# Mean squares of the first three row tiles from the transposed rows instead of from row copies

## The chip, the cores and the metric

One Trainium2 chip, all eight cores. Each core runs the same program on its own share; no core waits for another. The time of a run is that of the slowest core, in microseconds (us).

## The reference, cut to what matters

The reference is one step of a hybrid layer: RMSNorm of x, one input projection to seven groups (retention q, k, v, g and differential attention q, k, v), two kinds of attention, an output projection, and an MLP, for 2048 prompt rows and 32 decode rows. What the change touches is the first norm:

```python
def rms_normalize(x, eps):
    xf = x.astype(jnp.float32)
    return xf * lax.rsqrt(jnp.mean(xf * xf, axis=-1, keepdims=True) + eps)
...
h = rmsnorm(x, norm_mix_pre)
z = h @ w_in
```

The kernel multiplies x by the weights with the gains folded in, and puts the factor `rstd` of each row on the result afterwards. So it needs the mean square of each row of 1024 numbers by the time the first projection leaves its bank.

## The kernel before, in words

A core projects row tiles of 128 rows: its two own tiles, called a and z, the 14 tiles of other cores' rows, whose keys and values it needs, and 32 decode rows. A tile's rows come transposed (`x`, 128 partitions by 8 blocks of 128 rows, line 488). ScalarE rounds them to a high part (`rows_high`, line 738), VectorE takes the rest as a low part (`rows_low`, line 937). The weights come in blocks of 1024x512 (DKB, DVB, DQ, RK, RV, RQ, RG), each in four quarters, and are split the same way: `split_hi` on ScalarE (line 247), `split_lo` on VectorE (line 261). A projection is 24 matmuls, three for each of the 8 blocks (`project`, line 1231).

The work goes by slots: in slot s each engine walks through its own list, written out by hand, and what it does in a slot is in program order on that engine. The first projections are (a, DKB), (z, DKB), (tile 0, DKB), (a, DVB), (z, DVB). Behind the projection of slot s TensorE transposes the rotated output of slot s - 1 (`after`, line 1264). Before that VectorE makes the cosine and sine terms (`terms`, lines 943 and 950), which needs `rstd`, and GpSimd adds them (`rotate`, line 671). The decode rows are projected from the raw weights in small matmuls between the large ones (`dec_pieces`, line 1212). A quarter's `split_lo` waits for these.

The mean squares come from a second copy of the rows, not transposed (`x_rows`, 128 rows by 1024, line 494), one load of 512 KB for each tile, into two buffers by turns. `row_mean` (lines 729 to 734) waits for it, squares it on ScalarE with a running sum and scales the sum to `meansq`; GpSimd raises that to the power -1/2 (`power`, line 642). The order of tiles is a, z, tile 0, the decode rows, then the others. `row_mean(0)` and `row_mean(1)` stand on ScalarE ahead of slot 0, `row_mean(2)` in slot 2 and `row_mean(3)` in slot 3.

In slot 0 ScalarE and VectorE also make the high and low parts of tile 0 (`rows_high(2)`, `rows_low(2)`). In slot 2 ScalarE splits the first half of block DVB, behind `row_mean(2)`, and in slot 3 the other half. All loads are issued from one queue, SP, in the order of lines 536 to 556. The load of rows m waits until the sum of rows m - 2 is done.

Of the kernel before, what the change touches and what calls it, by code (L numbers as in the profile page):

```python
# [7 lines left out]
ALU = mybir.AluOpType  # L8
# [54 lines left out]
class Schedule:  # L63
# [4 lines left out]
    def __init__(self):  # L68
# [38 lines left out]
        self.round_at.setdefault(0, []).append(2)  # L107

# [163 lines left out]
def mixing(nc, sch, g, ffn):  # L272
# [125 lines left out]
    s_hi, s_lo = sem("rows_hi"), sem("rows_lo")  # L398
    s_z, s_rope, s_rot, s_kg = sem("projected"), sem("rope_terms"), sem("rotated"), sem("k_scaled")
# [81 lines left out]
    with nc.Block() as block:  # L481
        @block.sync
        def _(sp):
# [6 lines left out]
            def load_rows(m):  # L490
                t = sch.mean_tile[m]
                if m >= 2:
                    sp.wait_ge(s_ss, m - 1)
                sp.dma_start(row[m % 2][:], g["xdr_d"] if t == DEC_TILE else g["xr_d"][t]).then_inc(s_row[m % 2], 16)
# [46 lines left out]
            load_rows(0)  # L541
# [3 lines left out]
            load_rows(1)  # L545
# [4 lines left out]
            load_rows(2)  # L550
# [177 lines left out]
        def _(act):  # L728
            def row_mean(m):
                t = sch.mean_tile[m]  # L730
                act.wait_ge(s_row[m % 2], 16 * (m // 2 + 1))
                nc.scalar.activation(row[m % 2][:], row[m % 2][:], ACT.Square, accum_out=ss[:, t:t + 1]).then_inc(s_ss, 1)
                act.wait_ge(s_ss, m + 1)
                nc.scalar.activation(ms[:, t:t + 1], ss[:, t:t + 1], ACT.Copy, scale=1.0 / D, bias=NORM_EPS).then_inc(s_ms, 1)
# [121 lines left out]
            rows_high(0)  # L856
            act.wait_ge(s_gains, 16)
            g["split_hi"](act, DKB)
            rows_high(1)
            row_mean(0)  # L860
            row_mean(1)
            for s in range(NU):
# [25 lines left out]
                for v in sch.round_at.get(s, []):  # L888
                    rows_high(v)
                if s in sch.mean_at:  # L890
                    row_mean(sch.mean_at[s])
# [40 lines left out]
        def _(dve):  # L932
            steps = Chain(sem("dve_steps"))

            def rows_low(v):
                dve.wait_ge(s_hi, v + 1)
                nc.vector.tensor_tensor(out=x_lo[v % 3][:], in0=x_raw[v % 3][:], in1=x_hi[v % 3][:].bitcast(F32),  # L937
# [193 lines left out]
            rows_low(0)  # L1131
            g["split_lo"](dve, DKB)
            rows_low(1)
            for s in range(NU):
# [16 lines left out]
                for v in sch.round_at.get(s, []):  # L1151
                    rows_low(v)
                if (wb := att_block(a, JOIN)) is not None:
# [47 lines left out]
        def _(pe):  # L1201
# [39 lines left out]
            def dec_bank_free(b):  # L1241
# [6 lines left out]
                if b == RG:  # L1248
                    pe.wait_ge(s_exp, 2 * UNITS * B)

# [192 lines left out]
            for s in range(NU):  # L1443
# [6 lines left out]
                if s < NU:  # L1450
                    project(s)
                if s == 0:
# [467 lines left out]
```

## Time and profile before

| | us |
|---|---|
| median of three timed runs | 807.05 (806.92 to 807.32) |
| profiled execution | 805.85 |
| its span on the slowest core, core 4 | 804.3 |
| spans of the eight cores | 801.0 to 804.3 |
| TensorE matmul busy on core 4 | 763.3, 95% |
| VectorE busy | 390.1, 49% |
| ScalarE busy | 328.3, 41% |
| GpSimd busy | 171.0, 21% |

The span runs from the first to the last instruction of a core. Busy time of an engine is the time in which it had at least one instruction; matmuls are pipelined, and their ends are modelled. A timeline row gives the start in us, the length in us, the engine, the line of the kernel, the operation with its output and inputs, the shape and the count of merged instructions, and in square brackets how long the engine had been idle before, and what released it. Lines of rows are those of the kernel before.

### The profile page before, as it was taken

How to read it: one execution, taken by the hardware profiler on the slowest of the kernel's cores; microseconds unless marked ns; L12 is line 12 of the kernel's file. 1: busy time of each engine (PE TensorE's matmuls, PEld its weight loads, DVE VectorE, ACT ScalarE, POOL GpSimd, SP SyncE). 2: the span in 40 equal slices, each digit the busy share in tenths (PEclk: the TensorE clock that was granted, in tenths of full speed). 3: DMA queues.
4: the chain of work that ended last, by engine and by line, in shares of the span. 5: the costliest groups of instructions: out<-in, count | busy, mean ns of one | idle time of the engine just before them, and what ended most of it. 6: DMA issues, size and time to landing. Idle time of an engine off the chain costs nothing.

```text
span 804.3 us, 15751 instructions; the slowest of 8 cores (801.0 to 804.3 us)
## 1 busy us (share of the span) xinstructions
PE 763.3 (95%) x5165; PEld 647.0 (80%) x5165; DVE 390.1 (49%) x708; ACT 328.3 (41%) x700; POOL 171.0 (21%) x202
## 2 busy tenths in 40 slices
PE   4899999999999799999999999999879899999994
PEld 3677777777777578888788887888879899999994
DVE  3464332323435644545435454554575777844423
ACT  5443333333524433433334242545671564553420
POOL 0211201111211141223312233022242233200000
PEclk9999999999999899999999999999979999999997
DMA  8999988887679265244145123055543355456501
GB/s 248 257 278 299 256 242 256 240 261 236 191 167 236 63 149 116 59 110 85 45 115 110 45 71 118 10 193 172 162 175 106 116 200 197 148 182 209 189 23 53
DMA packets 64588, 128.43 MB, mean 160 GB/s; under 512 B 7552, under 2 KB 36096, under 8 KB 62336
## 3 DMA queue, kind: packets, MB, share of 16 engines
q1 hardware_dynamic: 64512, 127.43, 55.1%
q8 instruction: 46, 0.75, 0.4%
q14 instruction: 30, 0.25, 0.1%
HBM read 112.06 MB, written 15.35 MB: 158 GB/s over the span
## 4 chain that ended last, share of the span: by engine, by line
PE 87%; DMA 5%; DVE 2%; issue 1%; ACT 1%; SPq 1%; POOL 1%; POOLq 0%; DVEq 0%; ACTq 0%
PE bank L1231 45%; PE bank L1533 13%; PE bank L1794 11%; PE bank L1325 4%; DMA x_rows<-xr 3%; PE bank L1296 3%; PE bank L1312 2%; DMA k_lo<-k_lo_scratch 2%; PE bank L1274 2%; PE bank L1212 1%; PE bank L1264 1%; PE bank L1343 1%; PE bank L1367 1%; DVE w_lo L261 1%; SPq L228 1%
## 5 line engine op out<-in xcount | busy, mean ns | idle before, releaser
L1231 PE MATMUL bank<-w_hi,rows_hi 128*128 128x512 f32 x560 | 228.0, 407 | 1.9 <-DVE w_lo L261 1.8
L1231 PE MATMUL bank<-w_hi,rows_lo 128*128 128x512 f32 x560 | 220.6, 394 | 0.0
L1231 PE MATMUL bank<-w_lo,rows_hi 128*128 128x512 f32 x560 | 220.0, 393 | 0.0
L1231 PEld LDWEIGHTS bank<-w_hi,rows_hi 128*128 128x128 f32 x560 | 106.4, 190 | 33.4 <-issue 13.4
L1231 PEld LDWEIGHTS bank<-w_hi,rows_lo 128*128 128x128 f32 x560 | 106.1, 190 | 23.4
L1231 PEld LDWEIGHTS bank<-w_lo,rows_hi 128*128 128x128 f32 x560 | 106.5, 190 | 20.0
L671 POOL TENSOR_TENSOR rotated<-cos_term,sin_term 128x512 f32<-128x512 f32 x36 | 47.1, 1309 | 306.6 <-DVE sin_term L950 306.6
L261 DVE SCALAR_TENSOR_TENSOR w_lo<-w_raw,gains,w_hi 128x512 fp32r<-128x512 f32 x120 | 83.1, 758 | 36.8 <-ACT w_hi L247 29.5
L1533 PE MATMUL bank<-cols_hi,w_hi 128*128 128x260 f32 x320 | 92.5, 289 | 6.1 <-POOL cols_lo L1611 2.9
L1533 PE MATMUL bank<-cols_hi,w_lo 128*128 128x260 f32 x320 | 91.4, 286 | 0.0
L1533 PE MATMUL bank<-cols_lo,w_hi 128*128 128x260 f32 x320 | 91.3, 285 | 0.0
L805 ACT ACTIVATE probsT<-bank 128x512 f32<-128x512 f32 (+1 forms) x32 | 18.7, 584 | 148.0 <-PE bank L1312 148.0
L247 ACT ACTIVATE w_hi<-w_raw,gains 128x512 fp32r<-128x512 f32 x120 | 75.5, 714 | 3.7 <-DMA w_raw<-wblk 3.7
L1794 PE MATMUL bank<-hidden_hi,w_lo 128*128 128x260 f32 x256 | 72.3, 283 | 0.0
L1794 PE MATMUL bank<-hidden_hi,w_hi 128*128 128x260 f32 x256 | 72.3, 282 | 0.0
L1794 PE MATMUL bank<-hidden_lo,w_hi 128*128 128x260 f32 x256 | 72.1, 282 | 0.0
L1533 PEld LDWEIGHTS bank<-cols_hi,w_hi 128*128 128x128 f32 x320 | 61.3, 191 | 8.0 <-issue 8.0
L258 DVE TENSOR_TENSOR w_lo<-w_raw,w_hi 128x1024 fp32r<-128x1024 f32 x40 | 46.5, 1220 | 43.2 <-ACT w_hi L247 43.2
L1533 PEld LDWEIGHTS bank<-cols_hi,w_lo 128*128 128x128 f32 x320 | 61.3, 192 | 0.0
L1533 PEld LDWEIGHTS bank<-cols_lo,w_hi 128*128 128x128 f32 x320 | 61.2, 191 | 0.0
L796 ACT ACTIVATE probs<-bank,minus_maxima 128x512 f32<-128x512 f32 (+1 forms) x80 | 46.4, 595 | 32.3 <-DVE minus_maxima L995 32.3
L937 DVE TENSOR_TENSOR rows_lo<-x,rows_hi 128x1024 fp32r<-128x1024 f32 x32 | 40.2, 1256 | 37.8 <-ACT rows_hi L738 37.8
(202 smaller groups left out, 1060.0 us busy)
## 6 DMA issues: line engine op xcount, KB each, us to landing
w_raw<-wblk SPq DMA_DIRECT2D x100, 512.0 KB, 8.3
x<-xt SPq DMA_DIRECT2D x32, 512.0 KB, 4.8
x_rows<-xr SPq DMA_DIRECT2D x16, 512.0 KB, 9.4
cache_kT<-kct SPq DMA_DIRECT2D x8, 1024.0 KB, 9.3
cache_v<-vct SPq DMA_DIRECT2D x8, 1024.0 KB, 9.3
k_hi_scratch<-kT_hi_out SPq DMA_DIRECT2D x16, 256.0 KB, 4.9
k_lo_scratch<-kT_lo_out SPq DMA_DIRECT2D x16, 256.0 KB, 5.4
v_scratch<-v SPq DMA_DIRECT2D x16, 256.0 KB, 5.8
```

Source lines behind the costliest of these rows:

```text
L247: last = nc.scalar.activation(w_hi[i][:, c], w_raw[i][:, c], ACT.Copy, scale=1.0 if gain is None else gain)
L258: last = nc.vector.tensor_tensor(out=w_lo[i][:, c], in0=w_raw[i][:, c], in1=w_hi[i][:, c].bitcast(F32), op=ALU.subtract)
L261: last = nc.vector.scalar_tensor_tensor(out=w_lo[i][:, c], in0=w_raw[i][:, c], scalar=gain, in1=w_hi[i][:, c].bitcast(F32), op0=ALU.mult, ...
L671: nc.gpsimd.tensor_tensor(out=rn[nr % 3][:], in0=t1[nr % 2][:], in1=t2[nr % 2][:], op=ALU.add).then_inc(s_rot, 1)
L796: last = nc.scalar.activation(p[w % 2][:, c, b * N + c0:b * N + c1], SB[c][:, c0:c1], ACT.Exp, bias=nm[w % 2][:, c, b:b + 1], accum_out=l[ ...
L805: nc.scalar.activation(aT[x % 2][:, 0:n], T[:, 0:n], ACT.Copy).then_inc(s_aev, 1)
L937: nc.vector.tensor_tensor(out=x_lo[v % 3][:], in0=x_raw[v % 3][:], in1=x_hi[v % 3][:].bitcast(F32), op=ALU.subtract).then_inc(s_lo, 1)
L1231: last = nc.tensor.matmul(Z[n % 2][:], x[:, k, :], w[:, k * N:(k + 1) * N], start=(k == 0 and q == 0), stop=(k == KT - 1 and q == 2))
L1296: last = nc.tensor.matmul(SB[c][:, 0:n], l_[rows, j * P:(j + 1) * P], m[rows, b * N:b * N + n], start=(q == 0), stop=(q == 2))
L1325: last = nc.tensor.matmul(O[:, 0:HD], aT[x % 2][:, n * P:(n + 1) * P], vh[:, k * HD:(k + 1) * HD], start=(k == 0), stop=(b == B - 1 and n ...
L1533: last = nc.tensor.matmul(out[:, 0:COLS], w, r, start=(start and q == 0), stop=(stop and q == 2))
L1794: last = nc.tensor.matmul(PB[(FT + d) % WIDE][:, 0:COLS], w, r, start=(k == 0 and q == 0), stop=(k == FT - 1 and q == 2))
```

## The change

The three loads of `x_rows` for tiles a, z and 0 are gone. In their place:

- ScalarE squares the transposed rows (`row_squares`), 128x1024, into the buffer that held the row copy, behind `rows_high` of the same tile.
- VectorE folds the squares from 1024 to 512 to 256 columns (`folded`), behind `rows_low`. `rows_low` of these tiles now also waits for the squares, since the buffer that they read is loaded anew once the rows have been used.
- TensorE sums over the partitions with two matmuls of 128x128 squares by a column of ones into one column of a bank (`sum_squares`): those of tiles a and z between the projections of slots 0 and 1, that of tile 0 behind the projection of slot 1.
- ScalarE scales from the bank to `meansq`, at the places where `row_mean` stood.

The buffers for the remaining row loads stay the same; the decode rows' load now waits for the second sum.

```diff
--- before.py
+++ after.py
@@ -106,6 +106,7 @@
             self.round_at.setdefault(min(max(at + 2, first - 2), first - 1), []).append(v)
         self.round_at.setdefault(0, []).append(2)
 
+
         self.mean_tile = [a, z, 0, DEC_TILE, *prev[1:]]
         self.mean_no = {t: m for m, t in enumerate(self.mean_tile)}
         self.mean_at[2], self.mean_at[3] = 2, 3
@@ -396,6 +397,8 @@
     s_rt = [sem(f"rope_loaded{i}") for i in range(3)]
     s_ss, s_ms, s_rs, s_rv = (sem(n) for n in ("sumsq", "meansq", "rstd", "rstd_valid"))
     s_hi, s_lo = sem("rows_hi"), sem("rows_lo")
+    s_sx, s_fold = sem("row_squares"), sem("row_squares_folded")
+    SQ, OWN_SUMS = [bank[3], bank[7], bank[3]], 3
     s_z, s_rope, s_rot, s_kg = sem("projected"), sem("rope_terms"), sem("rotated"), sem("k_scaled")
     s_pv, s_st, s_S = sem("plain_copied"), sem("state_terms"), sem("state_set")
     s_tr, s_tev, s_tlo = sem("turned"), sem("turned_copied"), sem("turned_lo")
@@ -489,8 +492,7 @@
 
             def load_rows(m):
                 t = sch.mean_tile[m]
-                if m >= 2:
-                    sp.wait_ge(s_ss, m - 1)
+                sp.wait_ge(s_ss, m - 1)
                 sp.dma_start(row[m % 2][:], g["xdr_d"] if t == DEC_TILE else g["xr_d"][t]).then_inc(s_row[m % 2], 16)
 
             def load_rope(v):
@@ -538,16 +540,13 @@
             sp.dma_start(xdg[:], g["xd_d"].rearrange("p (k n) -> p k n", k=KT)).then_inc(s_xd, 16)
             g["load_weights"](sp, DKB)
             load_x(1)
-            load_rows(0)
             sp.dma_start(g["tabs"][:], g["tabs_d"]).then_inc(s_const, 16)
             load_rope(0)
             sp.dma_start(ident[:], g["ident_d"]).then_inc(s_const, 16)
-            load_rows(1)
             load_x(2)
             load_rope(1)
             load_rope(2)
             g["load_weights"](sp, DVB)
-            load_rows(2)
             sp.dma_start(droped[:], g["rope_d"][DEC_TILE]).then_inc(s_droped, 16)
             sp.dma_start(pick[:], g["pick_d"]).then_inc(s_more, 16)
             sp.dma_start(subw[:], g["subln_d"].to_broadcast([P, HD])).then_inc(s_more, 16)
@@ -728,10 +727,17 @@
         def _(act):
             def row_mean(m):
                 t = sch.mean_tile[m]
-                act.wait_ge(s_row[m % 2], 16 * (m // 2 + 1))
-                nc.scalar.activation(row[m % 2][:], row[m % 2][:], ACT.Square, accum_out=ss[:, t:t + 1]).then_inc(s_ss, 1)
+                if m >= OWN_SUMS:
+                    act.wait_ge(s_row[m % 2], 16 * ((m - OWN_SUMS) // 2 + 1))
+                    nc.scalar.activation(row[m % 2][:], row[m % 2][:], ACT.Square, accum_out=ss[:, t:t + 1]).then_inc(s_ss, 1)
                 act.wait_ge(s_ss, m + 1)
-                nc.scalar.activation(ms[:, t:t + 1], ss[:, t:t + 1], ACT.Copy, scale=1.0 / D, bias=NORM_EPS).then_inc(s_ms, 1)
+                nc.scalar.activation(ms[:, t:t + 1], ss[:, t:t + 1] if m >= OWN_SUMS else SQ[m][:, m:m + 1], ACT.Copy,
+                                     scale=1.0 / D, bias=NORM_EPS).then_inc(s_ms, 1)
+
+            def row_squares(m):
+                if m == 2:
+                    act.wait_ge(s_ss, 1)
+                nc.scalar.activation(row[m % 2][:], x_raw[m][:].rearrange("p k n -> p (k n)"), ACT.Square).then_inc(s_sx, 1)
 
             def rows_high(v):
                 act.wait_ge(s_x[v % 3], 16 * (v // 3 + 1))
@@ -854,9 +860,11 @@
                                      TO[:, 0:HEADS * r].rearrange("p (h n) -> p h n", h=HEADS)[:, :, 0:w], ACT.Copy).then_inc(r_ev, 1)
 
             rows_high(0)
+            row_squares(0)
             act.wait_ge(s_gains, 16)
             g["split_hi"](act, DKB)
             rows_high(1)
+            row_squares(1)
             row_mean(0)
             row_mean(1)
             for s in range(NU):
@@ -887,6 +895,8 @@
                     dec_out(b)
                 for v in sch.round_at.get(s, []):
                     rows_high(v)
+                    if v == 2:
+                        row_squares(2)
                 if s in sch.mean_at:
                     row_mean(sch.mean_at[s])
                 if (b := dec_block(s, 1)) is not None:
@@ -932,8 +942,17 @@
         def _(dve):
             steps = Chain(sem("dve_steps"))
 
+            def folded(m):
+
+                r = row[m % 2]
+                dve.wait_ge(s_sx, m + 1)
+                steps(dve, nc.vector.tensor_tensor(out=r[:, 0:512], in0=r[:, 0:512], in1=r[:, 512:1024], op=ALU.add))
+                nc.vector.tensor_tensor(out=r[:, 0:256], in0=r[:, 0:256], in1=r[:, 256:512], op=ALU.add).then_inc(s_fold, 1)
+
             def rows_low(v):
                 dve.wait_ge(s_hi, v + 1)
+                if v < OWN_SUMS:
+                    dve.wait_ge(s_sx, v + 1)
                 nc.vector.tensor_tensor(out=x_lo[v % 3][:], in0=x_raw[v % 3][:], in1=x_hi[v % 3][:].bitcast(F32),
                                         op=ALU.subtract).then_inc(s_lo, 1)
 
@@ -1129,8 +1148,10 @@
             nc.vector.tensor_tensor(out=xdg[:], in0=xdg[:], in1=gains[:, 0:KT].unsqueeze(2).to_broadcast([P, KT, DEC]),
                                     op=ALU.mult).then_inc(s_xdg, 1)
             rows_low(0)
+            folded(0)
             g["split_lo"](dve, DKB)
             rows_low(1)
+            folded(1)
             for s in range(NU):
                 a = s - ATT
                 if s in split_first:
@@ -1150,6 +1171,8 @@
                     factors(w)
                 for v in sch.round_at.get(s, []):
                     rows_low(v)
+                    if v == 2:
+                        folded(2)
                 if (wb := att_block(a, JOIN)) is not None:
                     join(*wb)
                 if (b := dec_block(s, 1)) is not None:
@@ -1248,6 +1271,14 @@
                 if b == RG:
                     pe.wait_ge(s_exp, 2 * UNITS * B)
 
+            def sum_squares(m):
+                pe.wait_ge(s_fold, m + 1)
+                if m == 2:
+                    pe.wait_ge(s_ms, 1)
+                for k in range(2):
+                    last = nc.tensor.matmul(SQ[m][:, m:m + 1], row[m % 2][:, k * P:(k + 1) * P], ones[:, 0:1], start=(k == 0), stop=(k == 1))
+                last.then_inc(s_ss, 1)
+
             def after(n):
                 _, tile, b = sch.proj[n]
                 if n in sch.turn:
@@ -1449,6 +1480,11 @@
                     turn_probs(*wb)
                 if s < NU:
                     project(s)
+                if s == 0:
+                    sum_squares(0)
+                    sum_squares(1)
+                if s == 1:
+                    sum_squares(2)
                 if s == 0:
                     pe.wait_ge(s_const, 16 * 2)
                 if (w := att_unit(a, OUT)) is not None:
```

## Rows read from the trace of the kernel before

**Rows 1.** Cores view: span and mean granted clock of a core.
```profile
core 4: 804.3 us, clock 0.981
...
core 7: 803.8 us, clock 0.977
```

**Rows 2.** Chain of waits of core 4: start, length in us, what.
```profile
19.71 14.77 DMA x_rows<-xr
```

**Rows 3.** Timeline, core 4, ScalarE: start, length, engine, line, operation [idle before].
```profile
6.28 1.06 ACT L738 ACTIVATE rows_hi<-x 128x1024 fp32r<-128x1024 f32 x1
...
22.44 0.20 ACT L734 ACTIVATE meansq<-sumsq 128x1 f32<-128x1 f32 x1
22.69 1.06 ACT L738 ACTIVATE rows_hi<-x 128x1024 fp32r<-128x1024 f32 x1
...
35.92 5.00 ACT L247 ACTIVATE w_hi<-w_raw,gains 128x512 fp32r<-128x512 f32 x8
```

**Rows 4.** Timeline, core 4, TensorE.
```profile
28.08 0.63 PE L1264 MATMUL bank<-ident,rotated 128*128 128x128 f32 x4 [1.12 <-POOL rotated L671]
...
36.49 0.66 PE L1264 MATMUL bank<-ident,rotated 128*128 128x128 f32 x4
38.97 0.47 PE L1231 MATMUL bank<-w_hi,rows_hi 128*128 128x512 f32 x1 [1.83 <-DVE w_lo L261]
...
46.14 0.63 PE L1264 MATMUL bank<-ident,rotated 128*128 128x128 f32 x4
```

**Rows 5.** Windows, core 4: stretch; busy PE, PEld, DVE, ACT, POOL; clock; DMA share, GB/s.
```profile
40.00:41.00 1.00, 1.00 (x4) 0.79 (x3) 1.00 (x3) 1.00 (x3) 0.00 (x0) 0.50 0.93 364
```

**Rows 6.** Timeline, core 7, all engines, by time.
```profile
7.15 1.06 ACT L738 ACTIVATE rows_hi<-x 128x1024 fp32r<-128x1024 f32 x1
...
10.53 1.41 DVE L261 SCALAR_TENSOR_TENSOR w_lo<-w_raw,gains,w_hi 128x512 fp32r<-128x512 f32 x2 [0.99 <-ACT w_hi L247]
...
19.79 1.22 DVE L937 TENSOR_TENSOR rows_lo<-x,rows_hi 128x1024 fp32r<-128x1024 f32 x1
...
26.95 0.63 PE L1264 MATMUL bank<-ident,rotated 128*128 128x128 f32 x4
...
36.33 0.65 PE L1264 MATMUL bank<-ident,rotated 128*128 128x128 f32 x4
...
42.31 0.60 PE L1264 MATMUL bank<-ident,rotated 128*128 128x128 f32 x4
```

**Rows 7.** Windows, cores 7 and 4, behind the wait of 2.0 us ahead of line 1439.
```profile
562.43:563.43 1.00, 1.00 (x5) 1.00 (x6) 1.00 (x6) 0.00 (x0) 0.00 (x0) 0.50 0.99 391
...
565.62:566.62 1.00, 1.00 (x9) 1.00 (x10) 1.00 (x6) 0.27 (x1) 0.00 (x0) 1.00 1.03 397
```

**Rows 8.** Timeline, core 4, VectorE.
```profile
6.22 0.43 DVE L1129 TENSOR_TENSOR dec_rows<-dec_rows,gains 128x256 f32<-128x256 f32 x1 [6.22 <-DMA dec_rows<-xd]
...
10.93 1.41 DVE L261 SCALAR_TENSOR_TENSOR w_lo<-w_raw,gains,w_hi 128x512 fp32r<-128x512 f32 x2 [2.27 <-ACT w_hi L247]
...
19.67 1.22 DVE L937 TENSOR_TENSOR rows_lo<-x,rows_hi 128x1024 fp32r<-128x1024 f32 x1
23.85 1.22 DVE L937 TENSOR_TENSOR rows_lo<-x,rows_hi 128x1024 fp32r<-128x1024 f32 x1 [2.96 <-ACT rows_hi L738]
25.00 0.74 DVE L943 SCALAR_TENSOR_TENSOR cos_term<-bank,rstd,rope 128x512 f32<-128x512 f32 x1
...
29.51 0.69 DVE L987 TENSOR_TENSOR kT_lo_out<-bank,kT_hi_out 128x512 fp32r<-128x512 f32 x1 [0.76 <-ACT kT_hi_out L786]
```

**Rows 9.** Timeline, core 4, VectorE: a pair with a wait between.
```profile
62.04 0.17 DVE L1052 MEMSET dec_q<- 128x128 f32 x1
62.38 2.51 DVE L1057 COPY dec_q<-dec_qT 64x4 f32<-64x4 f32 x8 [0.17 <-DVE dec_q L1052]
```

**Rows 10.** Tile view of `ones`, core 4, TensorE: count, least/median/largest ns.
```profile
L1733 PE MATMUL bank<-ones,out_squares x12: 163/250/271, 589.9 to 791.7; 128*128 128x1 f32 x8, 128*4 128x1 f32 x4
```

**Rows 11.** Timeline, core 4, GpSimd.
```profile
26.67 1.27 POOL L671 TENSOR_TENSOR rotated<-cos_term,sin_term 128x512 f32<-128x512 f32 x1 [2.99 <-DVE sin_term L950]
```

## The prediction

> **What bounds the kernel now.** I read the spans of the eight cores first, then the chain of waits, then the timelines of each engine over the first 50 us, on core 4 (the slowest) and on core 7. In the cores' view the reader is to see that the spans lie close together: 804.3 us on core 4 and 803.8 on core 7 [rows 1]. The profiled execution took 805.85 us, 1.55 over its span; the median of the timed runs is 807.05, 1.2 above it. In the chain of core 4 the only long piece early on that isn't TensorE work is one transfer: the third load of rows, issued at 19.71 us, lands 14.77 us later [rows 2]. ScalarE can't begin the high parts of the second weight block before that, because `row_mean(2)` stands ahead of `split_hi` in its queue; they start at 35.92 [rows 3], and TensorE, finished with the transposes of 36.49, idles 1.83 us before 38.97 [rows 4]. That is the stall which the change removes. What follows it runs at half clock for a while (granted 0.50 at 40 to 41 us [rows 5]).
>
> It isn't every core's stall. I take as mark the third set of transposes, `after(2)`: 46.14 us on core 4 [rows 4], 42.31 on core 7 [rows 6]. From the mark to the end of the span is 758.2 us on core 4 and 761.5 on core 7, which lost some 1.6 us at 562 us, where it ran at half clock after a wait of 2.0 us and core 4 after the same wait didn't [rows 5, 7]. So behind the mark the work is rigid, TensorE bound, and a shift of the mark is a shift of the end. Core 4 is late by 3.8 us at the mark; on core 7 the stall isn't there, and what the change costs there isn't paid for by it.
>
> **The change part by part.** I follow the one path to the mark. Let R be the end of `rows_low(1)` on VectorE: 19.67 + 1.22 = 20.89 on core 4 [rows 8], 19.79 + 1.22 = 21.01 on core 7 [rows 6].
>
> Folding. One `folded` is a 128x512 add and a 128x256 add with a wait between them. The nearest rows are 0.69 for 128x512 and 0.43 for 128x256 [rows 8], and the gap of a chained pair is 0.17 (a fill of 0.17 at 62.04, its follower at 62.38 [rows 9]): 1.29 us until its semaphore. Bounds: 0.96 if neither latency nor gap counts, 1.5 if both adds take longer with two operands from SBUF.
> The Trainium skill, "VectorE: DVE Perf Modes", section "The DRAIN you can't avoid", says that a semaphore between two VectorE operations costs nothing extra. The chained pair in the trace shows 0.17 us between them [rows 9], so I go by the row; by the page each fold would be 0.17 shorter and the path 0.3.
>
> Before R. `row_squares(0)` puts a Square of 128x1024 behind `rows_high(0)`, and `rows_low(0)` now waits for it. ScalarE starts such an operation about 0.96 after the one before and it lasts 1.06, so VectorE starts `rows_low(0)` 2.11 after `rows_high(0)` started, and comes to `split_lo` 1.15 + 0.69 + 0.17 + 0.35 = 2.36 later. On core 4: 6.28 + 2.11 + 2.36 = 10.75, ahead of 10.93, when it begins anyway [rows 3, 8]: no cost, the cover is the wait for the first weights. On core 7 `rows_high(0)` starts at 7.15: 11.62 instead of 10.53 [rows 6]. There the cover is gone, and 1.1 us come on the path, since TensorE starts its first projection straight behind this split. A part comes back, because the first matmuls run at the slow pitch and fewer would: between 0.5 and 1.1, I take 0.75. `row_squares(1)` (ScalarE is done with it by about 18.8) is hidden behind `split_lo`. So R' is 20.9 on core 4 and 21.75 on core 7.
>
> From R to `rows_high(2)`. `folded(1)` 1.29, then `sum_squares(1)` on TensorE, two matmuls at 0.25 each [rows 10], 0.5 with the weight load (0.3 to 0.8), then `meansq` on ScalarE 0.20 [rows 3] and 0.15 for two semaphores: 2.15 us. `rows_high(2)` stands behind both means in ScalarE's queue, so it starts at R' + 2.15: 23.05 on core 4, where it started at 22.69 when its data came [rows 3]. The loads of x that now land some 3 us sooner buy nothing, as this gate opens later. `project(1)` stands behind `sum_squares(1)` on TensorE and starts about 1.3 us later than now; that isn't on the path.
>
> From there to the first transposes. `rows_high(2)` 0.96, `row_squares(2)` 1.06 and 0.09: `rows_low(2)` starts at R' + 4.26. It takes 1.15 to the next operation (23.85 to 25.00), then come the fold's 1.21, then `terms(0)`, 1.67 to the start of `rotated` (25.00 to 26.67), then 1.41 to the transposes (26.67 to 28.08) [rows 4, 8, 11]. Sum: R' + 9.70. It was R + 7.19 on core 4 (28.08); on core 7 it was R + 5.94 (26.95 [rows 6]), bound by TensorE itself. TensorE ends `project(1)` and `sum_squares(2)` at about R' + 7.75, so it idles some 1.95 us ahead of `after(0)` on every core: a new wait, behind which stand `after(0)`, `project(2)` and the small matmuls of the decode rows.
>
> From the first transposes to the mark. `project(2)` with the decode pieces and `after(1)` took 8.41 us on core 4 (28.08 to 36.49 [rows 4]). Then `project(3)` needs the low parts of the second block. ScalarE turns `after(0)`'s output at R' + 10.25, takes `meansq` in 0.2 without waiting for any load, and splits from about R' + 11.1; VectorE's last gate is the decode pieces; the first quarter is there at R' + 14.7, well ahead of R' + 18.1, when TensorE wants it. So the 1.83 are gone, and so is the slow clock behind them: transposes and `project(3)` take 6.0 (5.98 on core 7, 36.33 to 42.31 [rows 6]; the 9.65 of core 4 hold the stall and the clock). The mark is at R' + 9.70 + 8.41 + 6.0 = R' + 24.1.
> Core 4: 45.0, 1.1 sooner than 46.14, span 803.2. Core 7: 45.85, 3.5 later than 42.31, span 807.3 (0.9 of lateness between its sets of transposes, where the second block's last quarter came late, is already given back in this sum).
>
> The other queues. The next load on SP, `load_rows(3)`, waits for the second sum, at about R' + 1.8, 22.7 instead of 23.89; the DQ block stands behind it and comes no later than now. 1.5 MB less are moved, and the later loads find a shorter queue, but behind the mark TensorE waits for none of them. POOL's `power(0)` and `power(1)` are ready by R' + 3.5, before VectorE wants them at R' + 6.6. Nothing else is moved.
>
> The slowest core thus goes from 804.3 to 807.3, the profiled time from 805.85 to 808.9. The median stands 1.2 above: if all of that is common to any run, 810.1; if it is a late load of rows such as core 4's, it falls away, 808.9. I take 809.3, 2.2 us above 807.05.
>
> **The rivals.**
> The new wait of 1.95 us brings the slow clock. For: core 4 after 1.83 idle and core 7 after 2.0 [rows 4, 5, 7]; against: core 4 after the same wait at 563 us kept full clock [rows 7]. Of ten waits of 1.8 to 2.1 us behind dense work on the eight cores (those three and seven more) two were followed by half clock; the waits of 2.1 us at 590 us, behind a stretch of small matmuls, were on all eight. Price: about 3.2 us at half speed, 1.6: 810.9, where it hits one of the two or three slowest cores.
> The additions cost less and just cancel the late core. At the low bounds (0.5 before R', folds 0.33 shorter twice, 0.2 less in the sum) core 7 is at 44.75, span 806.25, profiled time 807.8, and if the 1.2 of the median are late loads the new median is 807.8: no change that can be told.
> Faster. The stall that counts is the late third load: in every run some core has it, and that core sets the time, while on the others the new steps hide in the wait for the first transposes. For: core 4 is the slowest, and the chain goes through the load [rows 1, 2]. Against: on core 7 there is no such wait to hide in. It decides if the transposes come by R' + 6.7 or so, 3.0 us less than in my sum; then the slowest is core 7 at 803.8, time 805.4.
>
> **How the numbers follow.** About 0.2%, 1.6 us, is what can be told from no change. My forecast, 809.3, gets 0.42 (808.7 to 810.3); the slow clock on top 0.21; cancelling within 0.2% 0.25 (805.5 to 808.6); faster 0.12. That is 0.63 slower, 0.25 same, 0.12 faster. The range is 806.2 to 811.8: the slow clock with the upper bounds of fold and sum at the top, most of the cancelling case below.
>
> **What would show it.** Right: no x_rows load ahead of `xdr`; `rows_high(2)` at about 23.0 on core 4; `rows_low(2)` two us after it; a TensorE idle of 1.5 to 2.2 us ahead of the first transposes, put down to `rotated`, on every core; first transposes at 30.6 on core 4 and about 31.4 on core 7; no wait ahead of `project(3)`; the mark at 44.5 to 46.5 on all cores, closer together than now. Wrong: first transposes before 29 us on the typical core, a fold under 1.0 us, or a span that doesn't follow the mark.

## The result, and the profile after

The changed kernel takes 809.78 us (median of 16 runs, 807.38 to 856.96), the kernel before 807.18 in as many runs beside it: a ratio of 1.0028, 95% interval 1.0019 to 1.0038. It is slower, by 2.6 us. The profiled execution took 808.8 us. One thing is needed to read what follows: in many runs of the experiments pairs of cores ran at a mean granted clock of 0.95 or 0.915 instead of 0.98, with either kernel, so the whole times there tell little at 0.25%, and I read stretches of the traces and the mean spans of the undisturbed cores (0.976 or more; ± is the standard error over the runs).

From the page of the kernel after, core 5: the span, the busy times, the chain.

```profile
span 807.3 us, 15785 instructions; the slowest of 8 cores (801.3 to 807.3 us)
...
PE 767.2 (95%) x5177; PEld 652.5 (81%) x5177; DVE 393.2 (49%) x714; ACT 327.4 (41%) x697; POOL 169.2 (21%) x202
...
PE 89%; DVE 3%; DMA 3%; issue 2%; POOL 1%; SPq 1%; ACT 1%; DVEq 0%; POOLq 0%; ACTq 0%
```

The loads of rows have left the chain; before, the page gave them 3% of it, the largest part that wasn't TensorE's (one of them is [rows 2]). TensorE is as busy a share as it was. The early part, core 5, ScalarE's timeline:

```profile
16.99 1.04 ACT L740 ACTIVATE x_rows<-x 128x1024 f32<-128x1024 f32 x1
23.09 0.17 ACT L734 ACTIVATE meansq<-bank 128x1 f32<-128x1 f32 x1 [5.05 <-PE bank L1279]
23.96 0.17 ACT L734 ACTIVATE meansq<-bank 128x1 f32<-128x1 f32 x1 [0.70 <-PE bank L1279]
24.05 1.06 ACT L744 ACTIVATE rows_hi<-x 128x1024 fp32r<-128x1024 f32 x1
25.02 1.04 ACT L740 ACTIVATE x_rows<-x 128x1024 f32<-128x1024 f32 x1
```

VectorE's, from the low part of z (its end, 20.80 + 1.22 = 22.02, is R of the prediction; before: [rows 8]):

```profile
20.80 1.22 DVE L956 TENSOR_TENSOR rows_lo<-x,rows_hi 128x1024 fp32r<-128x1024 f32 x1
21.93 0.68 DVE L949 TENSOR_TENSOR x_rows<-x_rows 128x512 f32<-128x512 f32 x1
22.72 0.43 DVE L950 TENSOR_TENSOR x_rows<-x_rows 128x256 f32<-128x256 f32 x1
26.16 1.23 DVE L956 TENSOR_TENSOR rows_lo<-x,rows_hi 128x1024 fp32r<-128x1024 f32 x1 [3.02 <-ACT x_rows L740]
27.30 0.68 DVE L949 TENSOR_TENSOR x_rows<-x_rows 128x512 f32<-128x512 f32 x1
28.09 0.42 DVE L950 TENSOR_TENSOR x_rows<-x_rows 128x256 f32<-128x256 f32 x1
28.43 0.74 DVE L962 SCALAR_TENSOR_TENSOR cos_term<-bank,rstd,rope 128x512 f32<-128x512 f32 x1
```

TensorE's, the sums and the three sets of transposes (the answers to [rows 4, 6]):

```profile
22.49 0.50 PE L1279 MATMUL bank<-ones,x_rows 128*128 128x1 f32 x4
23.29 0.58 PE L1279 MATMUL bank<-ones,x_rows 128*128 128x1 f32 x4 [0.29 <-DVE x_rows L950]
...
29.27 0.50 PE L1279 MATMUL bank<-ones,x_rows 128*128 128x1 f32 x4
31.51 0.63 PE L1295 MATMUL bank<-ident,rotated 128*128 128x128 f32 x4 [1.75 <-POOL rotated L670]
...
39.80 0.66 PE L1295 MATMUL bank<-ident,rotated 128*128 128x128 f32 x4
40.21 0.48 PE L1254 MATMUL bank<-w_hi,rows_hi 128*128 128x512 f32 x1
...
45.78 0.60 PE L1295 MATMUL bank<-ident,rotated 128*128 128x128 f32 x4
```

The reader is to see the gate: ScalarE sits idle 5.05 us for a sum, and only behind both `meansq` come the high parts of tile 0 (24.05), their squares, the low parts (26.16), the fold, and then the cosine term, for which GpSimd and TensorE wait. TensorE idles 1.75 us ahead of the first transposes. No wait stands ahead of `project(3)` (40.21).

The marks, over the eight cores (first and third set of transposes, counted from R):

| kernel | first set | third set, the mark |
|---|---|---|
| before | R + 5.92 to 7.19 | R + 20.18 to 25.25, mean 21.84 |
| after | R + 9.50 on all eight | R + 23.76 on seven, 25.38 on core 0 |

R itself stands at 21.55 before and 21.61 after, in the mean. So the late core's stall is gone, and the others pay for the new path: +2.1 us in the mean. Core 0 is the one on which the new wait was followed by half clock; its transposes and the windows behind them (stretch; busy PE, PEld, DVE, ACT, POOL; clock; DMA share, GB/s), then core 1's, after the same wait:

```profile
31.91 1.08 PE L1295 MATMUL bank<-ident,rotated 128*128 128x128 f32 x4 [1.70 <-POOL rotated L670]
```
```profile
31.91:35.91 4.00, 4.00 (x13) 3.34 (x14) 0.69 (x1) 2.83 (x6) 2.01 (x3) 0.57 1.00 329
```
```profile
31.06:35.06 4.00, 4.00 (x41) 3.21 (x45) 0.69 (x1) 3.28 (x7) 2.02 (x3) 1.00 0.97 308
```

On core 0 the granted clock is 0.57 over 4 us, on core 1 it is 1.00.

### The profile page after: what moved, and what is told of

Its sections match the earlier page's. It is cut to its first block, busy times and chain, and to the rows that moved or that the text cites. A ratio compares the mean times of both kernels' runs of the same rounds, so it can differ in the third digit from the quotient of the medians.

```text
span 807.3 us, 15785 instructions; the slowest of 8 cores (801.3 to 807.3 us)
## 1 busy us (share of the span) xinstructions
PE 767.2 (95%) x5177; PEld 652.5 (81%) x5177; DVE 393.2 (49%) x714; ACT 327.4 (41%) x697; POOL 169.2 (21%) x202
## 4 chain that ended last, share of the span: by engine, by line
PE 89%; DVE 3%; DMA 3%; issue 2%; POOL 1%; SPq 1%; ACT 1%; DVEq 0%; POOLq 0%; ACTq 0%
PE bank L1254 46%; PE bank L1569 14%; PE bank L1830 11%; PE bank L1356 4%; PE bank L1327 3%; DMA k_lo<-k_lo_scratch 2%; PE bank L1343 2%; PE bank L1235 2%; PE bank L1305 2%; PE bank L1295 1%; PE bank L1374 1%; PE bank L1398 1%; DVE w_lo L262 1%; DMA w_raw<-wblk 1%; PE bank L1776 0%
## 5 line engine op out<-in xcount | busy, mean ns | idle before, releaser
L1569 PE MATMUL bank<-cols_hi,w_hi 128*128 128x260 f32 x320 | 94.5, 295 | 6.1 <-POOL cols_lo L1647 2.9
L262 DVE SCALAR_TENSOR_TENSOR w_lo<-w_raw,gains,w_hi 128x512 fp32r<-128x512 f32 x120 | 83.1, 759 | 33.8 <-ACT w_hi L248 20.2
L1569 PE MATMUL bank<-cols_hi,w_lo 128*128 128x260 f32 x320 | 93.6, 293 | 0.0
L1569 PE MATMUL bank<-cols_lo,w_hi 128*128 128x260 f32 x320 | 93.5, 292 | 0.0
L1569 PEld LDWEIGHTS bank<-cols_hi,w_hi 128*128 128x128 f32 x320 | 64.4, 201 | 7.3 <-issue 7.2
L1569 PEld LDWEIGHTS bank<-cols_hi,w_lo 128*128 128x128 f32 x320 | 64.4, 201 | 0.0
L1569 PEld LDWEIGHTS bank<-cols_lo,w_hi 128*128 128x128 f32 x320 | 64.4, 201 | 0.0
```

The source lines that it names most:

```text
L262: last = nc.vector.scalar_tensor_tensor(out=w_lo[i][:, c], in0=w_raw[i][:, c], scalar=gain, in1=w_hi[i][:, c].bitcast(F32), op0=ALU.mult, ...
L1569: last = nc.tensor.matmul(out[:, 0:COLS], w, r, start=(start and q == 0), stop=(stop and q == 2))
```

## The experiments

My theory after the result: the mark is late by three things in one chain, the gate in ScalarE's queue, the fold of tile 0 in front of the cosine term on VectorE, and the sums on TensorE. Rivals: that the missing loads shift the other transfers; that tile 0 alone is to blame; that the row copies of before cost nothing.

**e1_gate.** The high parts and squares of tile 0 go ahead of the two means on ScalarE; its squares get a buffer of their own.

```diff
             row_squares(1)
+            rows_high(2)
+            row_squares(2)
             row_mean(0)
             row_mean(1)
...
-                if m == 2:
-                    act.wait_ge(s_ss, 1)
-                nc.scalar.activation(row[m % 2][:], ...
+                nc.scalar.activation(sqb[m], ...
```

> The changed kernel with rows_high(2) and row_squares(2) moved ahead of the two means on ScalarE; the squares of tile 0 go to a buffer of their own, so that they wait for nothing. R is the end of rows_low(1) on VectorE. Theory (a serial chain from R to the first transposes costs the time): rows_low(2) starts straight behind folded(1), R + 1.2 instead of R + 4.1; the first transposes stand at R + 7.7 (TensorE bound: sum_squares, project(1), sum_squares(2)) instead of R + 9.5; the mark (third transposes) at R + 22.0 instead of R + 23.8; the time 1.8 us below the changed kernel, so about 0.1% above the kernel before. Rival (the added work itself on TensorE and VectorE, or the lower clock of one die, costs the time): the transposes move, but the time stays at the changed kernel's within 0.5 us.

First transposes at R + 7.65, the mark at R + 21.92 on all eight cores: 1.84 of the 23.76 are the gate. No wait stands ahead of the first transposes. Core 4, TensorE:

```profile
28.26 0.50 PE L1279 MATMUL bank<-ones,dec_o_blocks 128*128 128x1 f32 x4
28.62 0.63 PE L1295 MATMUL bank<-ident,rotated 128*128 128x128 f32 x4
```

Time 1.0026 of before [1.0011, 1.004], on a chip where most cores ran at 0.95. I had expected some 0.1%, and by this ratio alone the rival, that the mark moves and the time doesn't, isn't excluded: the kernel after stood at 1.0028 on the first chip. The spans under e4_kept settle it.

**e2_foldlate.** The fold, the sum and the mean of tile 0 go one slot later, behind the terms that TensorE waits for.

```diff
                 if s == 2:
+                    folded(2)
...
-                    if v == 2:
-                        folded(2)
...
-                if s == 1:
+                if s == 2:
                     sum_squares(2)
```

> The changed kernel with folded(2) behind terms(1) on VectorE, sum_squares(2) behind project(2) on TensorE and row_mean(2) behind the second half of the DVB split on ScalarE. The gate on rows_high(2) stays. Theory: only the fold's 1.1 us leave the chain: first transposes at R + 8.4, mark at R + 23.2 (the two sums, 0.5, now lie behind), time 0.6 us below the changed kernel. Rival (what counts is the gate of the two means on ScalarE alone): first transposes stay at R + 9.5.

First transposes at R + 8.38, 1.12 sooner than in the kernel after and behind a wait of 0.97 or less; the mark at R + 23.08, only 0.68 sooner, since the third sum now stands between the first and the second transposes (0.60 at 38.82 on core 4). Time 1.0041 of before [1.0024, 1.0058].

**e3_both.** Both edits.

> Both edits together: the means no longer gate rows_high(2), and fold, sum and mean of tile 0 lie behind the first transposes. Theory: nothing but sum_squares(0) and (1) is left in front of project(1): first transposes at R + 7.2, mark at R + 22.0, time 1.8 us below the changed kernel, no more than the first edit alone, as TensorE is the bound in both. Rival (the two costs add up): 1.8 + 1.1 us, mark at R + 21.

First transposes at R + 7.27, but the mark at R + 21.96, the same as with the gate alone. The fold costs only while the gate makes it late: the two are in series, and once TensorE sets the pace, moving the fold gives nothing more. Time 1.002 of before [1.0005, 1.0035].

**e4_kept.** The kernel after, with the three loads of rows back in their old places, into a buffer that nothing uses yet.

```diff
+            def dead_rows(m):
+                if m == 2:
+                    sp.wait_ge(s_ss, 1)
+                sp.dma_start(kc[m // 2]..., g["xr_d"][t])
```

> The changed kernel with the three loads of rows issued as before, into a buffer that nothing reads, so that only their traffic and their place in the queue come back. Theory: nothing on the path waits for what stands behind them in the queue, since rows_high(2) is gated by the means and the DVB split starts at 32 us: time and mark as in the changed kernel, within 0.3 us; at most 0.9 us later on a core whose last DVB quarter lands late. Rival (the lighter queue pays for a part of the new chain): 1 to 3 us slower than the changed kernel, mark later than R + 24.8 on most cores.

First transposes at R + 9.50 (9.81 on one core) and the mark at R + 23.76 on six cores, 25.28 and 25.66 on the two that ran at half clock behind the wait: the kernel after, to the hundredth. 1.5 MB more or less change nothing up to the mark. So not the transfers.

Does the time follow the mark? The first four experiments and runs of the kernel before share one chip, and in each many cores ran at a mean clock of 0.949 to 0.951. The mean spans of these cores:

| kernel | mean mark | mean span at 0.95 |
|---|---|---|
| before | not traced on this chip | 811.4 ± 0.1 |
| e1_gate | R + 21.92 | 812.5 ± 0.2 |
| e3_both | R + 21.97 | 812.5 ± 0.1 |
| e2_foldlate | R + 23.08 | 813.8 ± 0.2 |
| e4_kept | R + 24.19 | 814.6 ± 0.4 |

From e4_kept to e1_gate the mark moves by 2.3 us and the span by 2.1, to e2_foldlate by 1.1 and 0.8. So it does, and the gate is worth its price in the time too. On such cores the kernel after (here with the dead loads) is 3.3 us behind before; most of the difference to undisturbed cores is explained below. The marks are those of the traced execution alone. What stays open is that e1_gate and e3_both stand 1.1 behind before there, though their marks are close to that of before on the other chips (R + 21.84 and 21.56).

**e5_after.** The kernel after again, on a second chip, beside the next three.

> The changed kernel again, beside the kernels of this call, so that they share its chip. Theory: first transposes R + 9.5 and mark R + 23.8 on every core but those that run at half clock behind the wait of 1.7 us; 2 us or 0.25% slower than the kernel before.

R + 23.76 on six cores, 25.30 and 25.28 on two with half clock. Its ratio, 1.0148 [1.0058, 1.0237], says more of the throttled pairs than of the kernel; on the undisturbed cores the mean span is 803.2 ± 0.4 against 802.0 ± 0.3 for before, on those at 0.95 it is 815.1 ± 0.6 against 812.3 ± 0.3.

**e6_best.** Both edits (e3_both), and the second sum moved behind `project(1)`, so that TensorE doesn't wait for its fold either; GpSimd takes its power `power(1)` behind its first `rotate` for that.

```diff
                 if s == 0:
                     sum_squares(0)
-                    sum_squares(1)
                 if s == 1:
+                    sum_squares(1)
```

> The changed kernel with the whole chain taken off the path: rows_high(2) and row_squares(2) ahead of the means, tile 0's fold, sum and mean behind the first transposes, and sum_squares(1) behind project(1), with power(1) behind the first rotate on GpSimd, so that project(1) waits for no fold. Theory: first transposes at R + 6.8 (project(1) from R + 0.7, 5.45, sum 0.5), mark R + 21.5, against a mean of R + 21.8 and a worst of R + 25.3 before: 2.3 us faster than the changed kernel, 0 to 1 us faster than the kernel before. Rival (what the chain costs is not what the time follows): the mark moves and the time stays within 0.5 us of the changed kernel's.

R + 6.77 and a mark of R + 21.48 on all eight cores, 2.28 sooner than in the kernel after and 0.36 sooner than the mean of before. Undisturbed cores: 800.7 ± 0.4, 1.2 below before, 2.5 below the kernel after. Cores at 0.95: 812.7 ± 0.5, against 812.3 ± 0.3 for before.

**e7_hybrid.** The kernel before, with the mean of tile 0 alone taken from the transposed rows, folded and summed late; tiles a and z by copies.

```diff
-            load_rows(2)
...
+                if s == 2:
+                    folded(2)
...
+                if s == 2:
+                    sum_squares(2)
```

> The kernel before with tile 0's mean alone taken from the transposed rows (fold, sum and mean behind the first transposes, squares in a buffer of their own); tiles a and z keep their row copies. So the third load of rows is gone and nothing else of the start. Theory: first transposes at R + 6.2 to 7.5 (rows_low(2) one us later for the squares), no wait ahead of project(3), mark R + 21.3 to 22.5; time within 0.5 us of the kernel before, or below it by what its late cores lose. Rival (the change's loss lies in tile 0's squares as such): close to the changed kernel, 2 us slower than before.

The mark at R + 20.59 to 23.03, mean 21.75: no sooner than before. The third load, the one long transfer of the chain [rows 2], is gone, and the scatter stays. Ahead of the first transposes it is a gate of the old kernel: `row_mean(1)` stands ahead of `rows_high(2)` on ScalarE and waits for the second load of rows. On core 5 its square starts at R + 0.01, when that load is there, `rows_high(2)` straight behind it at R + 1.36, and the first transposes stand at R + 7.68 behind a wait of 1.60. The kernel before has the same gate: on its cores 1, 4 and 6 `rows_high(2)` starts at R + 1.2 to 1.8 and the first transposes come at R + 6.6 to 7.2 instead of 5.92. No run moved `rows_high(2)` ahead of the means with the copies kept. On core 4 of this run it is something else, ahead of the second transposes: TensorE stands idle in the midst of the decode pieces.

```profile
37.97 0.41 PE L1235 MATMUL bank<-w_raw,dec_rows 128*32 128x128 f32 x2 [0.89 <-issue]
```

Eleven of the forty cores of before, e7, e8, e9 and e12 have this idle (0.30 to 2.34 us), released by nothing that the profile names; none of the kernels with tiles a and z summed from the transposed rows has it. On each of the eleven TensorE goes on 1.3 to 1.5 us after a packet of 16 KB has landed on the queue that brings instructions (here at 36.56). In the other nine traces this packet lands at 25.5 to 30.6 us, before the pieces begin. So TensorE seems to wait for its own instructions there; no run tested it.

Ratio 0.9953 [0.988, 1.0026]; but the undisturbed cores have a mean span of 803.1 ± 0.2, 1.2 above before. That is more than the mark explains, and stays open.

**e8_meanlate.** The kernel before with `row_mean(2)` one slot later, behind the weights: ScalarE no longer waits for that load ahead of the second block.

> The kernel before with one edit: row_mean(2) stands behind the second half of the DVB split on ScalarE instead of ahead of the first, so that a late third load blocks nothing. All loads stay. It prices the stall that the change was to remove. Theory: first transposes as before (R + 5.9 to 7.2), no wait ahead of project(3), mark R + 20.2 to 22 on all cores, worst core 3 us sooner than before; since only one core in eight had the stall, the median falls by 0 to 1 us. Rival (the stall is in every run and sets the time): 1.5 us or more faster than before.

The mark at R + 21.0 to 22.6 on seven cores, and at R + 24.5 on core 0, where TensorE has the idle of 2.34 us inside the decode pieces; the weights of this block had landed. Mean 22.2, against 21.84. Moving the wait alone gains nothing that shows here. Ratio 1.013 [0.9954, 1.0306]; undisturbed cores 803.0 ± 0.4 against 802.0 ± 0.3.

**e9_before, e10_after, e11_best.** The kernels before and after and e6_best, once more and on one chip.

> The kernel before, run as one of the kernels, for a second trace of it and its marks on eight more cores. Theory (in the kernel before the mark scatters with the landing of the third load of rows and of the second weight block, R + 20.2 to R + 25.5, mean about R + 22): mean R + 21.5 to 22.5, one to three cores of eight beyond R + 22.5. Rival (the first profile's late core was a rare case): all eight between R + 20.2 and R + 22.

> The changed kernel beside it on the same chip. Theory: mark R + 23.75 on every core with full clock behind the wait of 1.7 us and R + 25.3 where the clock is halved (one core in eight); 2 us or 0.25% slower than the kernel before.

> The changed kernel with the chain taken off the path, a second time, on a chip shared with the two others. Theory: mark R + 21.5 on every core, none at half clock, time 2.3 us below the changed kernel and 0 to 1 us below the kernel before. Rival: within 0.5 us of the changed kernel.

Marks: R + 20.14 to 22.72 (mean 21.56); R + 23.76 on five cores, 25.28 to 25.37 on three with half clock; R + 21.48 on all eight. Ratios 0.9969 [0.9911, 1.0026], 0.9969 [0.9852, 1.0086] and 1.0065 [0.9999, 1.013], too wide to rank them. Mean spans of the undisturbed cores: before 802.24 ± 0.15 (e9_before 802.17 ± 0.29), after 802.63 ± 0.24, best 800.62 ± 0.28. The best kernel is thus 1.2 to 1.6 us under before on such cores, on two chips. Its mark is only 0.1 to 0.4 sooner; most of the gain lies behind it (next section). On the cores at 0.95 there is no such gain: 812.1 ± 0.3 against 811.5 ± 0.3 for before and 814.2 ± 0.2 for the kernel after. That it beats before in the time of the slowest core isn't shown.

**e12_nomean.** The kernel before without the loads and squares of its first three tiles; their factor comes from a constant, so the mean squares of these three tiles are left out.

```diff
-            load_rows(0)
...
+                if m < 3:
+                    nc.scalar.activation(ss[:, t:t + 1], ones[:, 0:1], ACT.Copy).then_inc(s_ss, 1)
```

> The kernel before without the mean squares of the tiles a, z and 0: no load, no square, the factor made from a constant, all waits and orders else as before (the output of these tiles is left wrong). It is the most that any way of taking the three loads away could bring. Theory: first transposes R + 5.9, mark R + 20.2 on every core (8.3 and 6.0 between the sets, no late weights, no late row load): 1.5 to 2.5 us faster than the kernel before. Rival (the loads cost nothing on the typical core): mark mean within 0.5 us of the kernel before's.

First transposes at R + 5.92, the mark at R + 20.17 on seven cores and 21.53 on one, which has the idle inside the decode pieces (0.97). Undisturbed cores: 800.9 ± 0.5, 1.3 below before, with a mean mark 1.2 sooner than e9_before's. This is the floor. From it the marks add up: the three sums on TensorE bring 1.31 (e6_best, 21.48; 0.85 of it before the first transposes), waiting for the second fold 0.48 (e3_both, 21.96), the gate, with the fold behind it, 1.80 (the kernel after, 23.76). Over this floor the kernel before stands 1.4 to 1.7 in the mean, scattered over the cores. Of that 0.3 to 0.5 arise between the first and the second transposes, where the idle inside the decode pieces is, and no run shows that the copies cause it; the rest is their price.

## The step behind the mark

From the mark to the end I had called the work rigid, with 758.2 us on one core and 761.5 on another. It is 758.0 to 761.5 on the eight cores of before, 755.1 to 761.5 after, and 755.9 to 757.1 on the six undisturbed cores of e10_after. The kernels with tiles a and z summed from the transposed rows gain there in one place, the retention output at 562 us, and with either kernel the stretch scatters in another, at 250 to 270 us.

The gain first. Before, core 4, GpSimd, VectorE and TensorE (the wait that [rows 7] names):

```profile
561.90 3.03 POOL L689 TENSOR_TENSOR o_rstd<-o_meansq,minus_half 128x4 f32<-128x4 f32 x2 [0.84 <-ACT o_meansq L847]
```
```profile
561.87 1.21 DVE L258 TENSOR_TENSOR w_lo<-w_raw,w_hi 128x1024 fp32r<-128x1024 f32 x1
564.13 1.14 DVE L1123 SCALAR_TENSOR_TENSOR o_scaled<-o_scaled,o_rstd,ret_gate 128x128 f32<-128x128 f32 x4 [1.05 <-POOL o_rstd L689]
```
```profile
565.62 0.63 PE L1439 MATMUL bank<-ident,o_scaled 128*128 128x128 f32 x4 [2.03 <-DVE o_scaled L1123]
```

After, core 2, the same three:

```profile
565.03 1.02 POOL L688 TENSOR_TENSOR o_rstd<-o_meansq,minus_half 128x4 f32<-128x4 f32 x1 [0.79 <-ACT o_meansq L853]
```
```profile
565.05 1.25 DVE L259 TENSOR_TENSOR w_lo<-w_raw,w_hi 128x1024 fp32r<-128x1024 f32 x1
566.23 1.13 DVE L1142 SCALAR_TENSOR_TENSOR o_scaled<-o_scaled,o_rstd,ret_gate 128x128 f32<-128x128 f32 x4
```
```profile
567.72 0.63 PE L1470 MATMUL bank<-ident,o_scaled 128*128 128x128 f32 x4 [0.93 <-DVE o_scaled L1142]
```

Before, VectorE's subtraction of two operands from SBUF starts 0.03 us ahead of GpSimd's power, and the power, a thing of 1.01 us, ends 2.06 after its start, 0.88 after VectorE is done. After, GpSimd starts 0.02 us ahead; it takes 1.02, and the subtraction 1.25 instead of 1.21. VectorE's scaling then waits for nothing, and TensorE idles 0.93 instead of 2.03. It goes by who is first, on all 112 cores of the fourteen traces. Where VectorE leads, by 0.03 to 0.26 us (30 cores: before, e7, e8, e9, e12), the power lasts from 2.06 down to 1.82 and ends 0.87 to 0.88 behind VectorE; where GpSimd leads, by 0.02 to 0.39 (82 cores), it lasts 1.01 to 1.02. Among the 82 are ten cores of e7, e8 and e9, with TensorE at a granted 0.81 there: with the same program, the other order and the short wait, 0.53 to 0.58.

The Trainium skill, "SBUF — State Buffer", section "SBUF: two separate sides", says that a VectorE operation with two SBUF inputs and a GpSimd operation that reads SBUF share a port pair, which the first to start holds for its whole instruction while the other blocks. Where VectorE starts first the trace agrees, with 1.05 us more for the power; an estimate by that rule from the row of the subtraction would be up to 1.21. Where GpSimd starts first it doesn't: VectorE should then be held for the power's 1.01, and its subtraction lasts 1.21 to 1.26 on all 82 cores, at most 0.05 longer than elsewhere. The measurement decides: here only one of the two orders costs anything.

The second part of what comes back there is the clock: the diagonal matmuls behind a wait of 2.13 us take 1.71 on cores 0 to 5 of before and of e12_nomean, 0.99 to 1.26 on five of the same six of e10_after, and 1.18 to 1.71 after. On core 4 the granted clock is 0.50 in that stretch before and 1.00 in e10_after, where it falls to 0.51 in the 2.9 us that follow. Windows (columns as above), core 4 of before, then core 4 of e10_after:

```profile
592.73:594.44 1.71, 1.71 (x6) 1.39 (x6) 1.16 (x2) 1.71 (x3) 0.00 (x0) 0.50 0.91 247
```
```profile
593.53:594.52 0.99, 0.99 (x6) 0.78 (x6) 0.99 (x2) 0.99 (x2) 0.00 (x0) 1.00 0.93 252
```

From the first up-projection to its restart at 597 us it takes 35.7 before, 34.2 after and 33.8 in e10_after, in the mean of the undisturbed cores. Why GpSimd's start moved by 0.05 us against VectorE's isn't settled: ScalarE's `o_meansq` comes 0.05 sooner in relation to VectorE's work, and I see no reason for that in the program. That the order of the two starts decides is what the 112 cores show; no run swapped them on purpose.

At a lower clock the gain isn't there: on the cores of the 0.95 and 0.915 pairs that run at 0.81 in this stretch, it takes 36.0 to 36.6 with either kernel (e9_before 36.2 to 36.6, e10_after 36.0 to 36.3), as the kernel before has the short wait there too. That accounts for most of why the kernel after stands 0.4 to 1.3 us behind before on undisturbed cores and 2.7 to 3.3 on those at 0.95.

The scatter: TensorE waits at 251 to 259 us for the low part of a row tile, for nothing on most cores and up to 4.2 us on some, and then, at 262 to 270, 2.8 to 7.4 us for keys that come back from memory. In before the way from the mark to the end of that second wait is 220.0 to 222.0 us, in the kernel after 219.3 to 224.3. Its cores 1 and 2, TensorE:

```profile
264.64 0.69 PE L1327 MATMUL bank<-k_hi,q_hi 64*128 64x384 f32 x2 [4.86 <-DMA k_lo<-k_lo_scratch]
```
```profile
256.16 0.47 PE L1254 MATMUL bank<-w_hi,rows_hi 128*128 128x512 f32 x1 [2.66 <-DVE rows_lo L956]
268.99 0.69 PE L1327 MATMUL bank<-k_hi,q_hi 64*128 64x384 f32 x2 [7.14 <-DMA k_lo<-k_lo_scratch]
```

Core 2 loses 5.0 us there against core 1, and core 3 likewise (2.05 and 7.23). Such waits are found on some cores with every kernel (e9_before up to 1.4 for the low part, e8_meanlate up to 3.4), so nothing ties them to the change.

## Why the prediction was right, and where not

Forecast 809.3, measured 809.78, on the side foretold. Step by step:

- *Before R*: I put 0.75 on core 7, as `rows_low(0)` waits for the squares. It does (7.74 on core 5, 2.11 behind the start of `rows_high(0)`, as worked out), but R moved by 0.06 in the mean. Where x comes late, the weights do too: VectorE still idled 1.42 on core 5 and 1.99 on core 7 for `w_hi` ahead of `split_lo`. The cover that I took away on core 7 was there. On cores 3 and 6, where the weights came early, VectorE did come to `split_lo` some 0.75 late without idling, but there R is at its earliest (20.9, 20.8). This term of the sum was wrong for the cores that count.
- *Fold*: 1.22 (0.68, a gap of 0.11, 0.43) against 1.29. The gap is real: the second add starts 0.79 after the first, while an unchained operation starts 0.09 before the end of the one ahead of it (20.80 + 1.22, then 21.93). The rule of the Trainium skill that I weighed there ("VectorE: DVE Perf Modes", "The DRAIN you can't avoid"), no extra cost, doesn't hold here.
- *Gate and sum*: `rows_high(2)` at R + 2.03 against 2.15, `rows_low(2)` at R + 4.14 against 4.26. First transposes R + 9.50 against 9.70; the wait ahead of them 1.70 to 1.75 against 1.95, on every core. That it is this gate e1_gate shows.
- *To the mark*: R + 23.76 against 24.1, and the stall ahead of `project(3)` gone, as said. Core 4 at 45.11, forecast 45.0; core 7 at 46.69, forecast 45.85, because R was 22.92 there in this execution, from late weights. The 0.9 that I gave back on core 7 were put down to a late last quarter of the second block; that quarter had landed at 28.0, and the time is the idle inside the decode pieces (35.99, 0.57 of idle). It is gone on every core of the kernel after, so the sum holds.
- *Rigid behind the mark*: the step that failed. In the mean of the profiled executions it seems to hold (mark 43.4 to 45.6, span 802.8 to 804.8, so 759.4 and 759.2 between), but as a gain at 562 us and losses elsewhere. On cores 0 to 3 the wait at 562 us is 1.1 shorter; cores 2 and 3 lose more than that at 250 to 270 us. In this sum I had put both at nothing. Cores 4 to 7 ran at a mean clock of 0.971 to 0.973, against 0.977 to 0.982 before; in all sixteen runs of the kernel after they were at about this clock or below. In the trace it is a granted 0.81 in stretches from 559 to 703 us (on core 4 of 7.7, 5.5, 16.0, 8.1 and 10.7 us) that the trace of before doesn't have; from the mark to the end these four cores take 759.3 to 761.5, the undisturbed ones of e10_after 755.9 to 757.1. The cores at 0.96 to 0.976 have a mean span of 806.1 ± 0.3 in these runs, those above 803.5 ± 0.2. No like record of before exists but its profile. How much of the 2.6 is that clock stays open; the undisturbed cores of the other two chips give 0.4 ± 0.3 and 1.3 ± 0.5 for the change. So the forecast hit partly by misses that cancel: its mark was right to 0.4, its way from there to the end was not.
- *The slow clock*, which I gave 0.21: half clock came behind the new wait on 8 of 32 traced cores (e4, e5, e10 and after), and cost 1.5 to 1.6 at the mark, as priced; behind waits of about 1 us at most, or none, on none of 40 (e1, e2, e3, e6, e11). With eight cores it strikes one or more in each of the four traces. It belongs to the likeliest case, not beside it.
- *Cancelling* needed core 7 at 44.75; it came at 46.69, with no term at its low bound but R's.
- *Faster* needed the first transposes by R + 6.7. e11_best brings them at R + 6.77, but this doesn't test the point: of its 1.6 under before on the undisturbed cores the mark gives 0.1, and the retention output 1.7 (35.7 before, 33.9 to 34.0 here). Also, by my own sum 3.0 off core 7's 807.3 is 804.3 and a time of 805.9, not 803.8 and 805.4.

## What to carry to other kernels

Work that is taken off a load and put on the engines is paid on every core, while a late load is paid on the core that has it (marks all within 0.02 us against a scatter of 5): compare the marks of all cores, not the slowest core's stall. What is put into a queue that is in program order is priced by what stands behind it; here the additions cost 1.3 us for themselves and 2.3 more by where they stood. Where a VectorE operation on two SBUF operands and a GpSimd one start within some hundredths of a microsecond, a shift of the rest by nothing at all can move a microsecond there; look for such ties, and for waits that differ from core to core, before calling the rest rigid.

## What the runs showed of the hardware that I had not expected

- The tie at 562 us: 0.05 us between two starts decides over 1.1 us of TensorE's wait, and it costs in one order alone (power 2.06 instead of 1.01; subtraction 1.25 instead of 1.21).
- Half clock behind a wait of only 1.7 us in dense work, on a quarter of the cores; at 562 us, behind waits of 2.0 to 2.1, on 5 of the 30 cores at full clock of the traces of before, e7, e8, e9 and e12.
- The clock of a pair of cores falls on its own: in e11_best cores 0 to 3 had 0.98, cores 4 and 5 0.915 and cores 6 and 7 0.947, with spans of 798 to 802, 833 and 815 us.
- An idle of TensorE inside the decode pieces, 0.30 to 2.34 us on eleven of forty cores, that ends 1.3 to 1.5 us after a packet of the instruction queue has landed, and is absent where that packet comes during an earlier wait. That the packet is the cause isn't tested.
